# Router with tokens as the moving operand, selection ahead of the split tokens, and the expert loop with its few-token part first, in a two-layer decoder trunk on one core

## The chip, the cores and the metric

The kernel runs on one core of a Trainium2 chip. The metric is device microseconds (us) of one execution; several executions are timed and the median is taken. All numbers on where time goes come from one profiled execution.

## The reference

Two layers; each has a mixer (sparse attention, pooling, stick-breaking attention, three gates) and a channel part. The channel part of layer 0 is a dense SwiGLU, that of layer 1 a mixture of eight SwiGLU experts, of which each of the 256 tokens takes two. The change touches the second one:

```python
def swiglu(x, w_gate, w_up, w_down):
    return (jax.nn.silu(x @ w_gate) * (x @ w_up)) @ w_down

def moe_swiglu(h, w_router, w_gate, w_up, w_down):
    xf = h.reshape(b * l, d)                       # 256 x 1024
    logits = (xf @ w_router).astype(jnp.float32)   # 256 x 8
    top_val, top_idx = lax.top_k(logits, TOP_K)    # TOP_K = 2
    probs = jax.nn.softmax(top_val, axis=-1)
    combine = jnp.sum(jax.nn.one_hot(top_idx, N_EXPERTS) * probs[..., None], axis=1)
    out = jnp.zeros_like(xf)
    for e in range(N_EXPERTS):                     # each expert 1024 -> 1408 -> 1024
        out = out + combine[:, e:e + 1] * swiglu(xf, w_gate[e], w_up[e], w_down[e])
    return out
```

Here `h` is the RMS-normed `x`, scaled and shifted per feature by a conditioning vector ("modulated").

## The kernel before

**Products.** TensorE (PE) takes float32 in two ways. Most products split both operands into a high and a low part (`wh`/`whx` and `wl` for weights, `hTh` and `hTl` for tokens) and sum three products of parts. ScalarE (ACT) makes a high part with a copy (L1278 for weights), VectorE (DVE) a low part with a subtraction (L583). The others take plain float32, and then each product is two instructions in the trace.

**Weights.** SyncE (SP) loads weights into a ring of six 1 MB slots in a fixed order; a slot is loaded again when PE has used what was in it.

**From the mixer to the router (layer 1).** DVE normalises `x` into `xn`, PE transposes it into banks 0 to 3 (L808), and DVE (banks 0 and 2, L1568) and ACT (banks 1 and 3, L1261) write the modulated tokens to `hraw`, features by tokens. ACT copies `hTh` from it (L1266) and DVE subtracts `hTl` (L1574). The router is 32 plain products on PE, with 128 tokens as the stationary operand and 8 columns of `wroute` moving. `route()` on DVE ranks the eight logits of a token, writes `picked` (L1779), then the softmax weights `comb`, which need an exponential from ACT. PE counts with five small products how many earlier tokens chose each expert; DVE turns that into `place_of`, then `tokens_of` (how many tokens each expert has) and a 0/1 matrix `sel` (`select`, L1803). `gather(0, 0)` on PE picks the tokens of expert 0 out of `xnh` and `xnl`, the two parts of `xn`; ACT modulates them (`gathered_raw`, L1293) and takes their high part (`gathered_high`, L1302), DVE their low part (`gathered_low`, L1849).

**The expert loop.** PE, ACT, DVE and SP each run a hardware loop over the eight experts. On PE a pass waits for the gathered tokens (`xg_ready`), transposes `sel` (L1226), reads `tokens_of[e]` and branches. An expert with over 128 tokens runs the part for many tokens, `unit("moe", e)`: all 256 tokens, 660 products of parts, and 32 more for `gather(e + 1, 0)` behind them. Another runs `few_tokens(e)`: only gathered tokens, 261 instructions of the matmul kind, in which the gather for the next expert stands in the middle and eight products with `selT` put the rows back at the end. In the program the many-token part stands first, the few-token part behind it, and the end of the loop behind that.

Of the kernel before, what the change touches and what calls it, by code (L numbers as in the profile page):

```python
# [22 lines left out]
P = 128  # L23
# [55 lines left out]
def build_trunk(nc, x_in, c, positions, w_ada, b_ada, norm_gains, w_in, g_kv_latent, w_uk, w_uv,  # L79
# [125 lines left out]
    for l in range(DEPTH):  # L205
# [52 lines left out]
        if l == 1:  # L258
            job(2, "route", l)
            job(2, "count", l)  # L260
# [15 lines left out]
    with ctx:  # L276
# [86 lines left out]
        bcol = sb("bcol", [P, DEPTH, 4, KD])  # L363
        modc = sb("modc", [P, DEPTH, 4, KD])
# [383 lines left out]
        def _(pe):  # L748
# [185 lines left out]
            def unit(name, e):  # L934
# [39 lines left out]
                def down(ch):  # L974
# [137 lines left out]
            for l in range(DEPTH):  # L1112
# [90 lines left out]
                else:  # L1203
                    wait_free(pe, "route", l)
                    for t in range(TT):
                        for k in range(KD):
                            wait_h(l, 1, k)
                            for i, h in enumerate(tokens(k, slice(t * P, (t + 1) * P))):
                                last = mm(bank("route", l)[:, t * E:(t + 1) * E], h.bitcast(F32), wroute[:, k, :], k == 0 and i == 0, k == KD - 1 and i == 1)
                    last.then_inc(full_of("route", l), 1)  # L1210
# [12 lines left out]
                    with pe.Fori(0, E) as e:  # L1223
# [14 lines left out]
        def _(act):  # L1238
# [15 lines left out]

            def modulate(name, l, which):

                for j in (1, 3):
                    wait_full(act, name, l, j)
                    for m in range(2):
                        k = 2 * j + m  # L1260
                        last = act.activation(hraw[:, j, m * T:(m + 1) * T], bank(name, l, j)[:, m * T:(m + 1) * T], ACT.Identity,  # L1261
                                              scale=modc[:, l, 2 * which + 1, k:k + 1], bias=modc[:, l, 2 * which, k:k + 1])
                    last.then_inc(free_of(name, l, j), 1)
                    for i in (j - 1, j):
                        wait_read(act, name, l, i)
                        act.activation(hTh[:, 2 * i:2 * i + 2, :].rearrange("p a t -> p (a t)"), hraw[:, i, :], ACT.Copy).then_inc(hT_high, 1)  # L1266
# [44 lines left out]
            def walk(name, e, few=False):  # L1311
# [48 lines left out]
            for l in range(DEPTH):  # L1360
# [128 lines left out]
                modulate("hT", l, 1)  # L1489
# [5 lines left out]
                else:  # L1495
                    for t in range(TT):
                        act.activation(xnh[:, t, :], xn[:, t, :], ACT.Copy).then_inc(xn_high, 1)
                    act.wait_ge(route_d, 1)
                    act.activation(rsm[:, 5, 0:TT], rsm[:, 4, 0:TT], ACT.Exp).then_inc(route_e, 1)

                    gathered_raw(0, 0)
                    gathered_high(0)
                    wait_read(act, "count", 1)
                    with act.Fori(0, E) as e:
                        act.wait_ge(sel_turned, e + 1)
                        act.activation(selT[:, :], ps[:, 3, 0:T], ACT.Copy).then_inc(selT_ready, 1)
                        with act.If(has_many(act, e)):
                            walk("moe", e)
                            gathered_raw(e + 1, 0)
                            gathered_high(e + 1)  # L1510
                            stand_in(act, [(few_high, 2)])
                        with act.Else():
                            walk("moe", e, few=True)
# [14 lines left out]
        def _(dve):  # L1528
# [32 lines left out]
            def modulate(name, l, which):  # L1561

                dve.wait_ge(mod_ready, 2 * l + which + 1)
                for j in (0, 2):
# [5 lines left out]
                    last.then_inc(free_of(name, l, j), 1)  # L1570
                for j in range(4):
# [183 lines left out]
            def route():  # L1755

                wait_full(dve, "route", 1)
                lgt = rsm[:, 0, :]
# [333 lines left out]
```

## Time and profile before

| | |
|---|---|
| median of three runs | 1294.55 us (1291.41 to 1294.77) |
| the profiled execution's own time | 1292.73 us |
| its span | 1290.9 us |
| PE busy | 1133.0 us, 88% of the span |
| DVE, ACT, POOL busy | 820.0, 662.3, 259.2 us |
| chain that ended last, by engine | PE 60%, DVE 12%, DMA 12% |

Busy time is counted per engine over the span; 1.8 us of the execution lie outside the span. In rows of single instructions the columns are: start, duration, engine, line, operation, tile written and tiles read, shapes, count, and in brackets the idle time just before with what ended it. `PEld` is the load of PE's stationary operand. Line numbers are those of the kernel before.

### The profile page before, as it was taken

The page shows a single profiled execution, that of the slowest core. Times are in us where ns is not written, and L with a number is a line of the kernel's source. Part 1 is how long each engine was busy: PE and PEld are TensorE (multiplying, and loading weights), DVE is VectorE, ACT ScalarE, POOL GpSimd, SP SyncE. Part 2 cuts the span into 40 slices and gives each one's busy share as a digit, 9 for nine tenths or more (in the row PEclk, how much of TensorE's full clock was granted, in tenths as well). Part 3 has the DMA queues.
Part 4 walks back from the last instruction along what each step waited for, and adds up shares of the span by engine and source line. Part 5 has one row for each costly group of instructions (what it writes and reads, how often), then busy time and mean ns, then how long its engine had stood idle before and what let it go on. Part 6 is the DMA issues. An engine that isn't in the chain of part 4 may idle for free.

```text
span 1290.9 us, 17986 instructions
## 1 busy us (share of the span) xinstructions
PE 1133.0 (88%) x6966; PEld 1011.4 (78%) x6967; DVE 820.0 (64%) x934; ACT 662.3 (51%) x715; POOL 259.2 (20%) x202
## 2 busy tenths in 40 slices
PE   2689899968998898699999956999969999999996
PEld 2679788857986887589899755899958788887885
DVE  5794856475485647540724373766447979879796
ACT  2434665153133223434665254754447877878774
POOL 0559555210000000287564200000000000000000
PEclk9989999989898899789999966999979999999998
DMA  9797555146676768354433422875648989989892
GB/s 339 227 353 247 196 195 211 67 172 238 234 275 222 261 224 288 102 196 148 131 116 113 148 81 82 295 261 163 212 159 302 340 312 319 333 293 345 311 326 81
DMA packets 142173, 287.87 MB, mean 223 GB/s; under 512 B 9988, under 2 KB 69532, under 8 KB 141852
## 3 DMA queue, kind: packets, MB, share of 16 engines
q1 hardware_dynamic: 138716, 285.60, 63.7%
q8 instruction: 49, 0.80, 0.3%
q0 software_dynamic: 304, 1.05, 0.3%
q10 hardware_dynamic: 3088, 0.28, 0.2%
q14 instruction: 16, 0.13, 0.0%
HBM read 285.86 MB, written 1.05 MB: 222 GB/s over the span
## 4 chain that ended last, share of the span: by engine, by line
PE 60%; DVE 12%; DMA 12%; issue 6%; ACT 5%; POOL 2%; SPq 1%; POOLq 0%; DVEq 0%; ACTq 0%
PE ps L750 59%; DMA ring<-in_w_gate_moe 3%; DMA ring<-in_w_in 3%; POOL wl L583 2%; DMA ring<-in_w_gate_dense 2%; DVE acc L1594 2%; DMA ring<-in_w_ada 1%; DMA ring<-in_w_down_dense 1%; ACT wh L1278 1%; DVE wl L583 1%; DMA ring<-in_w_out 1%; ACT whx L1278 1%; DVE x L1745 1%; DMA ring<-in_w_up_dense 1%; ACT xn L1463 1%
## 5 line engine op out<-in xcount | busy, mean ns | idle before, releaser
L1278 ACT ACTIVATE wh<-ring 128x2048 fp32r<-128x2048 f32 (+2 forms) x138 | 252.2, 1833 | 194.8 <-DMA ring<-in_w_in 56.9
L583 POOL TENSOR_TENSOR wl<-ring,wh 128x512 fp32r<-128x512 f32 (+1 forms) x192 | 253.4, 1352 | 479.1 <-ACT wh L1278 448.8
L750 PE MATMUL ps<-hTh,wl 128*128 128x256 f32 x976 | 275.8, 283 | 0.0
L583 DVE TENSOR_TENSOR wl<-ring,whx 128x2048 fp32r<-128x2048 f32 (+2 forms) x90 | 182.0, 2048 | 96.9 <-ACT whx L1278 96.9
L583 DVE TENSOR_TENSOR wl<-ring,wh 128x2048 fp32r<-128x2048 f32 (+1 forms) x90 | 193.1, 2168 | 60.1 <-ACT wh L1278 60.1
L750 PE MATMUL ps<-hTh,wh 128*128 128x256 f32 x760 | 215.4, 283 | 2.4 <-DVE hTl L1574 1.9
L750 PE MATMUL ps<-hTl,wh 128*128 128x256 f32 x760 | 212.3, 279 | 0.0
L1278 ACT ACTIVATE whx<-ring 128x2048 fp32r<-128x2048 f32 (+2 forms) x90 | 154.3, 1723 | 105.7 <-DMA ring<-in_w_gate_dense 59.3
L750 PEld LDWEIGHTS ps<-hTh,wl 128*128 128x128 f32 x976 | 189.1, 194 | 0.0
L750 PEld LDWEIGHTS ps<-hTh,wh 128*128 128x128 f32 x760 | 144.8, 191 | 6.0 <-issue 5.5
L750 PEld LDWEIGHTS ps<-hTl,wh 128*128 128x128 f32 x760 | 144.7, 190 | 0.1
L750 PE MATMUL ps<-wl,xgh 128*128 128x512 f32 (+1 forms) x336 | 126.8, 377 | 0.0
L1594 DVE SCALAR_TENSOR_TENSOR acc<-ring,cond,acc 128x1024 f32<-128x1024 f32 x84 | 116.9, 1391 | 5.7 <-DMA ring<-in_w_ada 3.6
L750 PE MATMUL ps<-wl,hidh 128*128 128x512 f32 x286 | 113.7, 398 | 0.0
L750 PE MATMUL ps<-wh,hTh 128*128 128x256 f32 (+2 forms) x256 | 83.3, 325 | 22.2 <-DVE hTl L1574 9.7
L750 PE MATMUL ps<-whx,hidh 128*128 128x512 f32 x182 | 73.9, 406 | 9.8 <-DVE wl L583 9.8
L750 PE MATMUL ps<-wl,hTh 128*128 128x256 f32 (+2 forms) x256 | 82.4, 322 | 0.0
L750 PE MATMUL ps<-wh,hTl 128*128 128x256 f32 (+2 forms) x256 | 82.3, 322 | 0.0
L750 PE MATMUL ps<-wh,xgh 128*128 128x512 f32 (+1 forms) x196 | 77.2, 394 | 5.4 <-DVE wl L583 4.4
L750 PE MATMUL ps<-wh,xgl 128*128 128x512 f32 (+1 forms) x196 | 74.8, 382 | 0.0
L750 PEld LDWEIGHTS ps<-wh,hTh 128*128 128x128 f32 x256 | 51.9, 203 | 27.8 <-issue 14.2
L750 PE MATMUL ps<-whx,hidl 128*128 128x512 f32 x182 | 72.8, 400 | 0.0
(243 smaller groups left out, 2036.5 us busy)
## 6 DMA issues: line engine op xcount, KB each, us to landing
ring<-in_w_ada SPq DMA_DIRECT2D x48, 1024.0 KB, 6.7
ring<-in_w_down_moe SPq DMA_DIRECT2D x40, 1024.0 KB, 5.0
ring<-in_w_in SPq DMA_DIRECT2D x38, 1024.0 KB, 5.1
ring<-in_w_gate_moe SPq DMA_DIRECT2D x32, 1024.0 KB, 7.5
ring<-in_w_up_moe SPq DMA_DIRECT2D x32, 1024.0 KB, 7.1
ring<-in_w_gate_moe SPq DMA_DIRECT2D x16, 768.0 KB, 4.6
ring<-in_w_up_moe SPq DMA_DIRECT2D x16, 768.0 KB, 4.5
ring<-in_w_down_dense SPq DMA_DIRECT2D x10, 1024.0 KB, 7.5
```

The source lines that it names most:

```text
L583: last = eng.tensor_tensor(low_of(key)[:, c], ring[:, slot(key), c], high_of(key)[:, c].bitcast(F32), ALU.subtract)
L750: return pe.matmul(o, a, b, start=start, stop=stop, **kw)
L1278: act.activation(high_of(key), ring[:, slot(key), 0:width(key)], ACT.Copy).then_inc(high, 1)
L1463: last = act.activation(s, s, ACT.Exp, bias=nmax[:, l, t, i:i + 1], accum_out=psum_exp[:, l, t, i:i + 1])
L1594: last = dve.scalar_tensor_tensor(out=o, in0=w[:, kk, :], scalar=cond[:, k:k + 1], in1=o, op0=ALU.mult, op1=ALU.add)
L1745: dve.scalar_tensor_tensor(out=x[:, t, :], in0=resid[:, t, :], scalar=rstd[:, n, t:t + 1], in1=x[:, t, :], op0=ALU.mult, op1=ALU.add).then ...
```

## The change

The router takes `wroute` as the stationary operand and 256 tokens of the unsplit `hraw` as the moving one: eight plain products into an 8 by 256 result, which DVE copies to `lgT` (a piece of the tile `rot`) and PE turns with two transposes. So it needs `hraw`, not `hTh` and `hTl`. ACT copies `xnh` ahead of the modulation instead of behind the weights. DVE makes `xnl` first, then routes; it places and selects before it makes `hTl`, the low part of a weight slot and the softmax weights. ACT waits for all of `hTl` before it writes gathered tokens, which lie over `hraw`.

In the many-token part the gather for the next expert stands ahead of the last down projection, and ACT modulates its result there. In the loop of PE, ACT and DVE the few-token part stands first and the many-token part behind it.

```diff
+        lgT = rot[:, :, :].rearrange("p a b -> p (a b)")[0:E, 0:T]
...
-        def has_many(eng, e):
-            return eng.value_load(tokens_of[0:1, bass.ds(e, 1)], min_val=0, max_val=T) > P
+        def has_few(eng, e):
+            return eng.value_load(tokens_of[0:1, bass.ds(e, 1)], min_val=0, max_val=T) <= P
...
+                    if name == "moe":
+                        pe.wait_ge(sig_done, count(un, NCH, NCH))
+                        gather(e + 1, 0)
                     for key in halves:
                         wait_split(pe, key, e)
...
                     wait_free(pe, "route", l)
+                    for k in range(KD):
+                        wait_read(pe, "hT", l, k // 2)
+                        last = mm(bank("route", l)[0:E, 0:T], wroute[:, k, :], hraw[:, k // 2, (k % 2) * T:(k % 2 + 1) * T], k == 0, k == KD - 1)
+                    last.then_inc(full_of("route", l), 1)
+                    wait_read(pe, "route", l)
+                    wait_free(pe, "route_turned", l)
                     for t in range(TT):
-                        for k in range(KD):
-                            wait_h(l, 1, k)
-                            for i, h in enumerate(tokens(k, slice(t * P, (t + 1) * P))):
-                                last = mm(bank("route", l)[:, t * E:(t + 1) * E], h.bitcast(F32), wroute[:, k, :], k == 0 and i == 0, k == KD - 1 and i == 1)
-                    last.then_inc(full_of("route", l), 1)
+                        last = pe.transpose(bank("route_turned", l)[:, t * E:(t + 1) * E], lgT[:, t * P:(t + 1) * P], ident[0:E, 0:E])
+                    last.then_inc(full_of("route_turned", l), 1)
...
-                        with pe.If(has_many(pe, e)):
+                        with pe.If(has_few(pe, e)):
+                            few_tokens(e)
+                        with pe.Else():
                             unit("moe", e)
-                            gather(e + 1, 0)
                             pe.wait_ge(full[7], e + MOE_FIRST[7] + 1)
                             stand_in(pe, [(few_turned, NCH), (few_sum, 2)])
-                        with pe.Else():
-                            few_tokens(e)
...
+                    if name == "moe" and not few and (kind, ch, h) == ("down", NCH - 1, 1):
+                        gathered_raw(e + 1, 0)
+                        gathered_high(e + 1)
...
+                    for t in range(TT):
+                        act.wait_ge(xn_done, TT * (2 * l + 1) + t + 1)
+                        act.activation(xnh[:, t, :], xn[:, t, :], ACT.Copy).then_inc(xn_high, 1)
+                    for j in (1, 3):
+                        modulated("hT", l, 1, j)
+                    for i in range(4):
+                        modulated_high("hT", l, i)
...
+                    act.wait_ge(hT_low, 16)
                     gathered_raw(0, 0)
                     gathered_high(0)
```

On PE, between the transposes of `xn` and the counts, the order before was the following; the second and third rows alternate 16 times, and `ps` is the accumulator memory.

```order
L808 MATMUL ps<-cst,xn 128x128 x16
L750 MATMUL ps<-wroute,hTh 128x8
L750 MATMUL ps<-wroute,hTl 128x8
...
L750 MATMUL ps<-picked,cst 128x8 x5
L750 MATMUL ps<-sel,xnh 128x128
```

In the changed kernel PE has in the same place (`big` holds `hraw`, `rot` holds `lgT`):

```order
L810 MATMUL ps<-cst,xn 128x128 x16
L752 MATMUL ps<-big,wroute 8x256 x8
L1217 MATMUL ps<-cst,rot 128x8 x2
L752 MATMUL ps<-picked,cst 128x8 x5
L752 MATMUL ps<-sel,xnh 128x128
```

Thirty-two products with 8 moving columns became eight with 256, and two transposes are new.

On DVE, from `picked` to the end of the stage before the loop, the order before was:

```order
L1779 TENSOR_TENSOR picked<-rsm 128x16
...
L1782 TENSOR_TENSOR rsm<-multi 128x2
L1785 TENSOR_SCALAR rsm<-rsm 128x2
...
L1791 TENSOR_TENSOR comb<-multi 128x16
L1796 SCALAR_TENSOR_TENSOR place_of<-ps,picked 128x2x8
L1797 TENSOR_SCALAR place_of<-place_of 128x2x8
L1798 CAST tokens_of<-ps 128x8
L1803 TENSOR_SCALAR sel<-cst,place_of 128x128 x2
L1849 TENSOR_TENSOR xgl<-big,xgh 128x512 x2
L583 TENSOR_TENSOR wl<-ring,wh 128x2048
```

and in the changed kernel:

```order
L1808 TENSOR_TENSOR picked<-rsm 128x16
...
L1811 TENSOR_TENSOR rsm<-multi 128x2
L1815 SCALAR_TENSOR_TENSOR place_of<-ps,picked 128x2x8
L1816 TENSOR_SCALAR place_of<-place_of 128x2x8
L1835 TENSOR_SCALAR sel<-cst,place_of 128x128 x2
L1818 CAST tokens_of<-ps 128x8
L1601 TENSOR_TENSOR hTl<-big,hTh 128x512 x4
L585 TENSOR_TENSOR wl<-ring,wh 128x2048
L1823 TENSOR_SCALAR rsm<-rsm 128x2
...
L1829 TENSOR_TENSOR comb<-multi 128x16
L1881 TENSOR_TENSOR xgl<-big,xgh 128x512 x2
```

The four `hTl` and one `wl` moved from ahead of the router to behind the selection, with the softmax weights.

On PE the loop's rows before were the following: its head, the branch, the first row of the many-token part, the branch at that part's end, the first row of the few-token part, and the loop's end.

```order
L1226 MATMUL ps<-cst,sel 128x128 x2
...
L1228 COMPARE_AND_BRANCH
...
L750 MATMUL ps<-hTh,wh 128x256
...
L1228 UNCONDITIONAL_BRANCH
...
L750 MATMUL ps<-wh,xgh 128x512
...
L1223 COMPARE_AND_BRANCH
```

In the changed kernel they are:

```order
L1234 MATMUL ps<-cst,sel 128x128 x2
...
L1236 COMPARE_AND_BRANCH
...
L752 MATMUL ps<-wh,xgh 128x512
...
L1236 UNCONDITIONAL_BRANCH
...
L752 MATMUL ps<-hTh,wh 128x256
...
L1231 COMPARE_AND_BRANCH
```

So the pass that jumps over the other part into its own is now the many-token one, and the pass that jumps over the other part to the loop's end is the few-token one.

## Rows read from the trace of the kernel before

**Rows 1.** The page: the span, and PE's instruction queue (packets, MB, share).

```profile
span 1290.9 us, 17986 instructions
q8 instruction: 49, 0.80, 0.3%
```

**Rows 2.** Stretches: us; PE, PEld, DVE, ACT, POOL busy (count); PE clock, DMA share, GB/s.

```profile
776.20:783.40 7.20, 7.06 (x32) 6.90 (x32) 0.00 (x0) 0.03 (x1) 0.00 (x0) 0.50 0.00 0
848.50:942.60 94.10, 94.10 (x695) 88.44 (x693) 47.10 (x31) 39.19 (x27) 0.00 (x0) 1.00 0.58 191
942.60:953.80 11.20, 0.69 (x3) 0.29 (x2) 6.63 (x10) 7.40 (x13) 0.00 (x0) 0.57 0.34 114
1063.00:1117.10 54.10, 52.86 (x265) 44.95 (x263) 45.83 (x35) 42.16 (x40) 0.00 (x0) 1.00 0.91 322
```

**Rows 3.** The chain of waits from router to first expert: start, us, what.

```profile
757.88 12.28 PE ps L750 x64
...
770.25 0.19 DVE rsm L1759
...
772.61 2.31 PE ps L750 x10
...
775.45 0.18 DVE tokens_of L1798
...
775.65 0.49 DVE sel L1803 x2
...
776.28 7.07 PE ps L750 x32
...
783.37 2.90 ACT big L1293 x8
```

**Rows 4.** Timeline around the modulation, ACT and DVE.

```profile
752.35 1.89 ACT L1278 ACTIVATE wh<-ring 128x2048 fp32r<-128x2048 f32 x1
...
755.05 1.90 DVE L1568 TENSOR_SCALAR big<-ps,modc 128x256 f32<-128x256 f32 x4 [0.86 <-PE ps L808]
755.47 1.02 ACT L1261 ACTIVATE big<-ps,modc 128x256 f32<-128x256 f32 x2 [1.23 <-PE ps L808]
```

**Rows 5.** Groups by shape: prices of operations like the new ones (count, busy, mean ns).

```profile
L1497 ACT ACTIVATE xnh<-xn 128x1024 fp32r<-128x1024 f32 x2 | 2.0, 1058 | 0.0
L750 PE MATMUL ps<-yaT,ring 128*128 128x256 f32 x96 | 21.0, 379 | 0.0
L1957 DVE COPY ycT<-ps 128x256 f32<-128x256 f32 x4 | 1.7, 414 | 0.0
```

**Rows 6.** Timeline: start of expert 0 on PE, and a low part on DVE.

```profile
738.40 2.29 DVE L583 TENSOR_TENSOR wl<-ring,wh 128x2048 fp32r<-128x2048 f32 x1 [14.15 <-ACT wh L1278]
...
788.17 0.69 PE L1226 MATMUL ps<-cst,sel 128*128 128x128 f32 x2 [4.83 <-DVE xgl L1849]
793.27 0.79 PE L750 MATMUL ps<-wh,xgh 128*128 128x512 f32 x1 [4.41 <-DVE wl L583]
```

**Rows 7.** DMA queues in 786 to 794, 848 to 942, 942 to 954, and 954 to 1290.

```profile
q8 instruction: 2, 0.03, 2.1%
...
q8 instruction: 5, 0.08, 0.3%
...
q8 instruction: 5, 0.08, 4.5%
...
q1 hardware_dynamic: 44142, 98.56, 83.9%
```

**Rows 8.** Timeline from expert 1 (many tokens) to expert 2, DVE and PE.

```profile
946.09 1.29 DVE L1849 TENSOR_TENSOR xgl<-big,xgh 128x512 fp32r<-128x512 f32 x2 [16.63 <-ACT xgh L1302]
...
952.48 0.68 PE L1226 MATMUL ps<-cst,sel 128*128 128x128 f32 x2 [9.87 <-issue]
953.82 0.79 PE L750 MATMUL ps<-wh,xgh 128*128 128x512 f32 x1 [0.65 <-issue]
```

**Rows 9.** Timeline from expert 2 to expert 3 on PE, both with few tokens.

```profile
1008.60 0.38 PE L1226 MATMUL ps<-cst,sel 128*128 128x128 f32 x2
1009.31 0.49 PE L750 MATMUL ps<-wh,xgh 128*128 128x512 f32 x1 [0.32 <-issue]
```

**Rows 10.** Timeline of PE behind an idle of 4.18 us, in layer 0.

```profile
515.61 0.77 PE L750 MATMUL ps<-whx,hidh 128*128 128x512 f32 x1 [4.18 <-DVE wl L583]
...
520.43 0.57 PE L750 MATMUL ps<-whx,hidl 128*128 128x512 f32 x1
520.85 0.40 PE L750 MATMUL ps<-whx,hidh 128*128 128x512 f32 x1
521.08 0.40 PE L750 MATMUL ps<-wl,hidh 128*128 128x512 f32 x1
```

More of the change, by code:

```diff
@@ L1253, in root, with modulated, modulated_high @@
                 act.activation(guess[:, n, t:t + tiles], var[:, n, t:t + tiles], ACT.Sqrt).then_inc(guess_done, tiles)
+            def modulated(name, l, which, j):
+                wait_full(act, name, l, j)
+                for m in range(2):
+                    k = 2 * j + m
+                    last = act.activation(hraw[:, j, m * T:(m + 1) * T], bank(name, l, j)[:, m * T:(m + 1) * T], ACT.Identity,
+                                          scale=modc[:, l, 2 * which + 1, k:k + 1], bias=modc[:, l, 2 * which, k:k + 1])
+                last.then_inc(free_of(name, l, j), 1)
+            def modulated_high(name, l, i):
+                wait_read(act, name, l, i)
+                act.activation(hTh[:, 2 * i:2 * i + 2, :].rearrange("p a t -> p (a t)"), hraw[:, i, :], ACT.Copy).then_inc(hT_high, 1)
             def modulate(name, l, which):
                 for j in (1, 3):
[L1258 to L1263, printed above, removed]
+                    modulated(name, l, which, j)
                     for i in (j - 1, j):
-                        wait_read(act, name, l, i)
-                        act.activation(hTh[:, 2 * i:2 * i + 2, :].rearrange("p a t -> p (a t)"), hraw[:, i, :], ACT.Copy).then_inc(hT_high, 1)
+                        modulated_high(name, l, i)
             def high_part(key, e=0, after_expert=False):
@@ L1559, in normalize_x, with modulated @@
                     dve.tensor_scalar(xn[:, t, :], x[:, t, :], rstd[:, n, t:t + 1], None, ALU.mult).then_inc(xn_done, 1)
-            def modulate(name, l, which):
+            def modulated(name, l, which):
                 dve.wait_ge(mod_ready, 2 * l + which + 1)
@@ L1570, in modulate, with modulated_low @@
                     last.then_inc(free_of(name, l, j), 1)
+            def modulated_low(l, which):
                 for j in range(4):
@@ L1782, in route @@
                 dve.tensor_tensor(rsm[:, 4, 0:TT], vals[:, 1, :], vals[:, 0, :], ALU.subtract).then_inc(route_d, 1)
+                wait_full(dve, "count", 1)
+                before = bank("count", 1)[:, 0:TT * E].rearrange("p (t e) -> p t e", t=TT)
+                own = place_of[:, :, 0:E]
+                link(dve.scalar_tensor_tensor(out=own, in0=before, scalar=1.0, in1=picked[:, :, :], op0=ALU.add, op1=ALU.mult))
+                link(dve.tensor_scalar(own, own, -1.0, None, ALU.add))
+                select(0)
+                dve.tensor_copy(tokens_of[:, :], bank("count", 1)[:, 2 * E:3 * E]).then_inc(free_of("count", 1), 1)
+                modulated_low(1, 1)
+                lower_part(dve, "vector", ("gate", "moe", 0, 1))
                 dve.wait_ge(route_e, 1)
@@ L2063, in _ @@
                             low_next(e, 1)
+                        with dve.Else():
+                            low_moe(4, e)
+                            low_moe(5, e)
+                            hidden(un, 0)
+                            low_moe(6, e)
+                            hidden_low(un, 0)
+                            low_moe(7, e)
+                            low_moe(8, e)
+                            low_moe(9, e)
+                            hidden(un, 1)
+                            low_moe(10, e)
+                            hidden_low(un, 1)
+                            low_moe(11, e)
+                            low_moe(12, e)
+                            low_moe(13, e)
+                            low_moe(14, e)
+                            low_moe(15, e)
+                            hidden(un, 2)
+                            low_moe(16, e)
+                            hidden_low(un, 2)
+                            low_moe(17, e)
+                            low_next(e, 0, 1)
+                            gathered_low(e + 1)
+                            stand_in(dve, [(few_yg, 2)])
                         low_next(e, 2)
```

64 lines of the change are left out of this document (18 added, 46 removed).

## The prediction

> **What bounds the kernel now.** I read the stretches first. In a pass of the expert loop with few tokens PE is busy for 52.86 of 54.10 us at full clock, and in the second pass, with many tokens, for all of 94.10 [rows 2]. So from the first expert product on, PE sets the pace: what makes the first product earlier, or shortens a gap of PE between passes, comes off the end one for one. DMA is busy for 0.91 of a few-token pass [rows 2], close behind PE, but no PE wait in the loop names it.
>
> Second, the chain of waits ahead of the loop. It goes through PE alone for 12.28 us (the 64 router instructions), then through DVE's ranking, PE's counts (2.31), DVE's placing and selecting, PE's gather (7.07) and ACT's modulation of gathered tokens [rows 3]. During the gather PE is granted half clock, 0.50, that is 1.2 of 2.4 GHz [rows 2].
>
> Third, the gaps of PE inside the loop. There are two large ones. Ahead of the first product of expert 0 PE idles 4.41 us; the profile names a low part of DVE as releaser, but that product needs only the low part of the first gate half, made at 738.40 [rows 6]. Its true neighbour is the instruction queue: two q8 packets lie in 786 to 794, each about 16 KB (0.80 MB in 49 [rows 1, 7]). PE has just branched over the many-token part. The other gap is 9.87 us behind expert 1, with "issue" as its releaser; the gathered tokens are ready at 947.38 (946.09 + 1.29), yet PE starts at 952.48 [rows 8]. Five q8 packets lie in 942 to 954 [rows 7]. There PE jumps over the few-token part to the loop's end and from there back to its start. From 954 on no q8 packet appears at all [rows 7], and a few-token pass follows another with 0.32 us of idle, though it takes both branches [rows 9]. So PE keeps some instructions: a jump into kept ones is nearly free, and one into others costs 4.4 to 4.9 us (4.41, and 9.87 for two).
>
> **The change part by part.**
>
> *Router.* The router now needs `hraw`. DVE has its tiles 0 and 2 at 756.0 and 756.95 (755.05 plus a half and the whole of 1.90), as before [rows 4]. ACT is free at 752.35 + 1.89 = 754.24, makes `xnh` first (two at 1.0 us [rows 5]), and then its two tiles at 1.02 us each [rows 4, 5], ready at 757.3 and 758.3, against 756.5 and 758.4 before. A plain product with 256 moving columns is two instructions of 0.219 us (21.0 us in 96 [rows 5]), 0.44 together and 3.5 for eight. Waiting for tiles in order, PE has two products done by 757.1, four by 758.2, six by 759.1 and the last by 760.0. The copy to `lgT` is priced at 0.4 by a copy of 256 columns from PSUM (0.414 [rows 5]), the two transposes at 0.7 by those of `sel` at half clock [rows 6]; with hand-overs the copy of 128 by 16 starts at about 761.3 instead of 770.25 [rows 3]. That is 9.0 us. DVE's `xnl` ends at 759.4, under the router. `select` ahead of `tokens_of` gives 0.2 (775.65 minus 775.45 [rows 3]). Ranking, counts, gather and modulation keep their durations. What DVE puts off (four `hTl`, a 2.3 us weight slot, the softmax weights, together about 6.5 us) lies under the 7.07 + 2.9 us of gather and modulation [rows 3]; if that cover were gone, it would cost what sticks out. Three waits are new. ACT waits for all of `hTl`, with the modulation of gathered tokens queued behind it; that ends some 3 us after `select`, 4 us ahead of the gather's end. DVE waits for PE's last transpose before `xnl`, which DVE's own modulation, reading those banks until 756.95, has outlasted. PE waits for the last gate activation of a many-token pass ahead of the moved gather, which the two products with hidden units before it already needed. Sum: 9.2. Bounds: 5 if the half clock begins before the router's eight products end (they then cost up to 3.5 more), 12.7 if the gather keeps full clock (3.5 less).
>
> *Start of expert 0.* PE falls through into the few-token part. 4.41 becomes about 0.5 (0.32 and 0.65 [rows 8, 9]): 3.9 us.
>
> *End of expert 0.* Here is a cost that the diff doesn't show. The few-token part used to run into the loop's end; now it has to jump over the many-token part, to instructions that were never loaded. Nothing queues behind it but PE itself: its transposes, then ACT's and DVE's turns. The gap is bounded by 0.3 [rows 9] and 4.9; I take 4.0, since the eight products with `selT` may still run while the fetch begins. An idle of that length also drops the clock. Behind one of 4.18 us products stay 0.43 us apart until 520.85 and then 0.23 [rows 10]: 12 products in 5.24 us instead of 2.8, 2.4 lost. I take 2.0. Sum: minus 6.0, between 0 and minus 7.3.
>
> *End of expert 1.* The many-token part now runs into the loop's end; one jump is left, back to the loop's start, which five packets of many-token code [rows 7] will have pushed out. The gap of 11.2 us between the passes [rows 2] becomes 4.9 + 0.7 + 0.65 = 6.2: 5.0 us won, between 0 and 10. The gather moves 32 instructions ahead inside PE's own work, which costs nothing there and makes the tokens ready under the last down projection, some 8 us earlier. That in itself is worth little: with one jump PE would be back at about 947.5, just when the tokens were ready before.
>
> *Later passes.* The third pass ends with the same jump as the first. Whether the loop's end is still kept is open. Kept must be at least the loop start and few-token part, about six packets with what is read ahead, both before and after. If the part that was used longest ago is dropped, the loop's end, used behind expert 1, survives; if the part loaded first is dropped, it is gone and costs another 6.0, once. The trace fits both. I take 0.
>
> The Trainium skill, page "Runtime: NRT & Kernel Launch", section "Instruction fetch mechanics", says that instructions are refilled in blocks of 16 KiB, 256 instructions, into a first-in-first-out store of 128 KiB on PE. The packets' size agrees; a strict first-in-first-out order would make the sum 6.0 smaller.
>
> Sum: 9.2 + 3.9 - 6.0 + 5.0 + 0 = 12.1. The profiled execution took 1292.73 us (span 1290.9 and 1.8 around it), so 1280.6; it lies 1.8 under the median of 1294.55 and inside the runs' range. I forecast 1281.
>
> **The rivals.**
>
> *The third pass pays as well* (loaded first, dropped first): 1280.6 + 6.0 = 1286.6. For it: the loop's end is loaded once, early, and then five or more packets follow. Against: none that I can name. Chance 0.27.
>
> *The jumps at the end of few-token passes are hidden* by the eight products ahead of them, or the clock holds: 1280.6 - 6.0 = 1274.6. For it: 0.32 us in [rows 9]. Against: there the target was kept, and the 32 gather products ahead of the 9.87 us gap hid nothing. Chance 0.13.
>
> *Every few-token pass pays*, and the kernel is slower. If PE keeps fewer packets than one round of loop start, few-token part and far-off loop end needs, the jumps at the end of passes 1 and 3 to 7 cost 6.0 each, 36 against 18.1 won: 1292.7 + 18 = 1311. It decides from the fourth such jump on. Against it: the round needs no more packets than before, when none was loaded after 954 [rows 7]. Chance 0.06. The same page and section of the skill also speaks of only two blocks, and says that a taken branch to a block outside this window forces a fetch; by that rule this rival would be the forecast. [Rows 7] and [rows 9] disagree, since both branches of a few-token pass were taken there without a packet.
>
> *The change does nothing measurable.* The PE gaps are not instruction fetches and stay where they are, and new waits between PE, DVE and PE in the router eat half of 9.2: 3 to 5 us are left, about 1289. For it: the profile names DVE, not a fetch. Chance 0.09.
>
> **How the numbers follow.** The likeliest is the sum, 0.45. From the rivals' ends 1274.6 and 1286.6 and the bounds of the router term (3.5 less, 4.2 more), I give 1273 to 1289, which leaves out the slower case and part of the last. Runs of this kernel differ by some 0.3%, 3.9 us, about what a measurement can tell from no change; faster by more than that means under 1290.7. The first three cases and a part of the last give 0.89 faster; the last gives 0.05 for the same; the fourth 0.06 slower.
>
> **What would show it.** Right: in the profile after, the copy of 128 by 16 near 761, the first expert product near 780 with under 1 us of idle; PE idle of about 4 us with a q8 packet between expert 0 and 1; about 5 us behind expert 1 instead of 9.87; nothing of the kind from the third or fourth pass on. Wrong: a router that ends behind 763, a first gather that is not at half clock, q8 packets in every pass, or PE waits in the loop that name a weight transfer because the passes start closer to the load.

## The result and the profile after

The changed kernel took 1288.2 us in the median of 20 runs (1283.1 to 1291.1), the kernel before 1294.8 us in 20 runs beside it (1288.6 to 1302.1): ratio 0.995, interval 0.9936 to 0.9963, so 6.6 us less (4.8 to 8.3). The forecast was 12 less. The profiled execution of the changed kernel took 1289.1 us, with a span of 1287.3; that of before had a span of 1290.9. The two profiles thus differ by 3.6 us and the medians by 6.6; the 20 executions of the changed kernel spread over 8 us and those of before over 13.5, so a profile tells where time goes and the medians tell how much.

To compare profiles I start the clock at the first transpose of `xn` on PE, which stood at 752.20 before and 751.07 after. "Gap" below always runs from the start of the last product of one pass to the first product of the next; the expectations count from that product's end, 0.3 to 0.6 us later. The forecast's 2.0 us for the clock behind expert 0 stand in the row of expert 1.

| stretch of PE, us | before | after | gain | forecast |
|---|---|---|---|---|
| first transpose of `xn` to first expert product | 41.07 | 29.54 | 11.5 | 13.1 |
| expert 0 (few tokens) to its last row | 54.97 | 55.32 | -0.35 | 0 |
| gap behind expert 0 | 0.49 | 6.87 | -6.4 | -4.0 |
| expert 1 (many tokens) to its last row | 93.60 | 98.18 | -4.6 | -2.0 |
| gap behind expert 1 | 11.49 | 8.11 | 3.4 | 5.0 |
| experts 2 to 7, to the last row of PE | 324.43 | 325.53 | -1.1 | 0 |
| sum | 526.05 | 523.55 | 2.5 | 12.1 |

The other 1.1 us of the 3.6 lie ahead of the first transpose, where nothing was changed.

The router and the selection, in the timeline after, on PE and DVE (start, duration, engine, line, operation, idle before with its releaser); they answer to [rows 3, 4, 6]:

```profile
755.88 5.71 PE L752 MATMUL ps<-big,wroute 128*8 128x256 f32 x16 [0.79 <-DVE big L1592]
...
761.70 0.41 DVE L1785 COPY rot<-ps 8x256 f32<-8x256 f32 x1 [3.60 <-PE ps L752]
...
762.26 0.26 PE L1217 MATMUL ps<-cst,rot 8*128 8x8 f32 x2 [0.67 <-DVE rot L1785]
762.55 0.17 DVE L1788 COPY rsm<-ps 128x16 f32<-128x16 f32 x1 [0.44 <-PE ps L1217]
...
764.91 1.28 PE L752 MATMUL ps<-picked,cst 128*128 128x8 f32 x10 [2.39 <-DVE picked L1808]
...
766.65 0.48 DVE L1835 TENSOR_SCALAR sel<-cst,place_of 128x128 fp32r<-128x128 f32 x2
...
767.12 2.49 DVE L1601 TENSOR_TENSOR hTl<-big,hTh 128x512 fp32r<-128x512 f32 x4
769.52 2.29 DVE L585 TENSOR_TENSOR wl<-ring,wh 128x2048 fp32r<-128x2048 f32 x1
...
780.61 0.79 PE L752 MATMUL ps<-wh,xgh 128*128 128x512 f32 x1 [0.62 <-issue]
```

Sixteen instructions in place of 64 take 5.71 us instead of 12.28, and DVE's put-off work (767.12 to 772.9) lies under the gather. The 4.41 us of idle ahead of the first product are gone.

The ends of experts 0, 1 and 2 on PE, which answer to [rows 8, 9]:

```profile
835.93 0.39 PE L752 MATMUL ps<-ygl,selT 128*128 128x512 f32 x1
841.53 0.69 PE L1234 MATMUL ps<-cst,sel 128*128 128x128 f32 x2 [5.21 <-issue]
842.80 0.58 PE L752 MATMUL ps<-hTh,wh 128*128 128x256 f32 x1 [0.58 <-issue]
...
940.98 0.39 PE L752 MATMUL ps<-whx,hidl 128*128 128x512 f32 x1
948.01 0.68 PE L1234 MATMUL ps<-cst,sel 128*128 128x128 f32 x2 [6.64 <-issue]
949.09 0.79 PE L752 MATMUL ps<-wh,xgh 128*128 128x512 f32 x1 [0.39 <-issue]
...
1004.76 0.40 PE L752 MATMUL ps<-ygl,selT 128*128 128x512 f32 x1
1005.00 0.38 PE L1234 MATMUL ps<-cst,sel 128*128 128x128 f32 x2
1005.55 0.50 PE L752 MATMUL ps<-wh,xgh 128*128 128x512 f32 x1 [0.17 <-issue]
```

Behind expert 0 PE waits 5.21 us for nothing the profile names, behind expert 1 6.64 us, and behind expert 2 not at all. Stretches of the same trace (us; PE, PEld, DVE, ACT and POOL busy; granted clock, DMA share, GB/s):

```profile
755.00:762.00 7.00, 5.81 (x17) 1.81 (x16) 3.40 (x6) 7.00 (x11) 0.00 (x0) 0.63 0.00 0
767.20:774.40 7.20, 7.06 (x32) 6.90 (x32) 5.54 (x12) 0.00 (x0) 0.00 (x0) 0.50 0.01 2
...
842.80:846.00 3.20, 3.20 (x15) 3.20 (x16) 3.04 (x3) 1.91 (x1) 0.00 (x0) 0.50 0.00 0
846.00:848.00 2.00, 2.00 (x11) 2.00 (x11) 1.50 (x1) 0.00 (x0) 0.00 (x0) 0.50 0.00 0
848.00:850.00 2.00, 2.00 (x16) 2.00 (x15) 0.00 (x0) 0.00 (x0) 0.00 (x0) 0.78 0.00 0
```

The many-token pass begins at half clock, until 848.9. And the instruction queue of PE in 836 to 842, 941 to 949 and 949 to 1287 (packets, MB, share), which answers to [rows 7]:

```profile
q8 instruction: 1, 0.02, 1.1%
...
q8 instruction: 2, 0.03, 1.5%
...
q8 instruction: 2, 0.03, 0.0%
```

In the gap behind expert 0 one packet starts at 838.4, in the idle, and a second at 842.2, outside the stretch shown and just ahead of the first product; in the gap behind expert 1 two start, at 945.4 and 948.5, where five lay before. The last two come inside the third pass, at 975.4 and 1001.3, and none delays PE; none comes after.

### The profile page after: what moved, and what is told of

It is laid out like the page before. It is cut to its first block, busy times and chain, and to the rows that moved or that the text cites. A ratio compares the mean times of both kernels' runs of the same rounds, so it can differ in the third digit from the quotient of the medians.

```text
span 1287.3 us, 17915 instructions
## 1 busy us (share of the span) xinstructions
PE 1132.9 (88%) x6920; PEld 1006.5 (78%) x6921; DVE 823.4 (64%) x935; ACT 662.0 (51%) x715; POOL 258.6 (20%) x202
## 4 chain that ended last, share of the span: by engine, by line
PE 62%; DMA 13%; DVE 10%; issue 6%; ACT 5%; POOL 3%; SPq 1%; POOLq 0%; ACTq 0%; DVEq 0%
PE ps L752 60%; DMA ring<-in_w_gate_moe 3%; DMA ring<-in_w_in 3%; POOL wl L585 3%; DMA ring<-in_w_gate_dense 2%; DVE acc L1621 2%; DMA ring<-in_w_out 1%; DMA ring<-in_w_ada 1%; ACT wh L1293 1%; DMA ring<-in_w_down_dense 1%; ACT whx L1293 1%; DVE x L1772 1%; DVE wl L585 1%; DMA ring<-in_w_up_dense 1%; ACT xn L1481 1%
## 5 line engine op out<-in xcount | busy, mean ns | idle before, releaser
L752 PE MATMUL ps<-hTh,wl 128*128 128x256 f32 x976 | 278.6, 285 | 0.0
```

Of the source, the lines that this page charges most:

```text
L752: return pe.matmul(o, a, b, start=start, stop=stop, **kw)
```

## The experiments

Each ran in five rounds beside the kernel before, which took 1295.1 to 1295.9 us in the medians of these sessions. The kernels differ from the changed kernel in the loop's order, in where the gather for expert 2 stands ("early", ahead of the last down projection; "late", behind it), and in the router.

**Router, old loop order, early gather.**

```diff
-                        with pe.If(has_few(pe, e)):
-                            few_tokens(e)
-                        with pe.Else():
+                        with pe.If(has_many(pe, e)):
                             unit("moe", e)
...
+                        with pe.Else():
+                            few_tokens(e)
```

> The changed kernel with the loop's old order: the many-token part first on PE, ACT and DVE. Router, selection order and the early gather stay. Theory (the new order costs more at the end of expert 0 than it saves): the idle of 5.2 us behind expert 0 and the half clock after it are gone, the 4.4 us ahead of expert 0 are back, and the gap behind expert 1 is near 10 us again; net 3 to 5 us under the changed kernel, about 1284 against 1288. Rival (the order is neutral or helps and the router won less than thought): 1288 to 1291.

1288.8 us (1283.7 to 1295.3), ratio 0.9954 (0.9922 to 0.9985): what the changed kernel reaches, without its loop order. The 3 to 5 us less that the theory gave to the old order were not there. First product 32.02 us after the first transpose, 9.05 less than before, with 4.17 us of idle ahead of it; no gap behind expert 0 (0.61 us). On PE behind expert 1:

```profile
933.74 0.39 PE L752 MATMUL ps<-whx,hidl 128*128 128x512 f32 x1
945.43 0.68 PE L1234 MATMUL ps<-cst,sel 128*128 128x128 f32 x2 [11.31 <-issue]
946.70 0.79 PE L752 MATMUL ps<-wh,xgh 128*128 128x512 f32 x1 [0.58 <-issue]
```

The gap is 12.96 us, longer than the 11.49 of before, though the tokens for expert 2 were ready early.

**Loop order alone.** The kernel before, with few tokens first on PE, ACT and DVE.

```diff
-                        with pe.If(has_many(pe, e)):
+                        with pe.If(has_few(pe, e)):
+                            few_tokens(e)
+                        with pe.Else():
                             unit("moe", e)
                             gather(e + 1, 0)
...
-                        with pe.Else():
-                            few_tokens(e)
```

> The kernel before with the loop's new order alone: few-token part first, old router, old place of the gather. Theory: 3 to 4 us slower than before, about 1298 against 1294.8: PE idle ahead of expert 0 under 1 us instead of 4.4, about 5 us of idle and half clock behind expert 0, 6 to 7 us behind expert 1. Rival (the order is the part that wins): 1290 to 1292.

1298.1 us (1292.2 to 1303.5), ratio 1.0001 (0.9971 to 1.0032). Expert 0 starts 3.7 us earlier (37.36 us after the first transpose); the gap behind it is 6.97, with 2.9 us more lost in the many-token pass (96.46 instead of 93.60); the gap behind expert 1 is 6.19, 5.3 shorter. 3.7 - 6.5 - 2.9 + 5.3 = -0.4: by the profiles the order pays for itself and no more. The theory's loss of 3 to 4 us does not show in the ratio; its interval, some 4 us to either side, excludes neither such a loss nor a small gain.

**The changed kernel with the late gather.**

```diff
-                    if name == "moe":
-                        pe.wait_ge(sig_done, count(un, NCH, NCH))
-                        gather(e + 1, 0)
...
                             unit("moe", e)
+                            gather(e + 1, 0)
```

> The changed kernel with the many-token part's gather back behind its last down projection, and ACT's work on it behind the part. Theory (behind expert 1 PE is held by its own jump, longer than the tokens take): within 1 us of the changed kernel, the gap behind expert 1 still 6 to 7 us. Rival (the early gather is what made that gap shorter): 3 to 5 us slower, gap near 10.

1289.5 us (1284.2 to 1294.7), ratio 0.9947 (0.9919 to 0.9974), not to be told from the changed kernel by time. Its gaps on PE:

```profile
835.54 0.40 PE L752 MATMUL ps<-ygl,selT 128*128 128x512 f32 x1
842.35 0.69 PE L1231 MATMUL ps<-cst,sel 128*128 128x128 f32 x2 [6.41 <-issue]
843.70 0.58 PE L752 MATMUL ps<-hTh,wh 128*128 128x256 f32 x1 [0.66 <-issue]
...
939.88 0.27 PE L752 MATMUL ps<-sel,xnl 128*128 128x128 f32 x1
944.99 0.69 PE L1231 MATMUL ps<-cst,sel 128*128 128x128 f32 x2 [4.83 <-DVE xgl L1878]
946.05 0.79 PE L752 MATMUL ps<-wh,xgh 128*128 128x512 f32 x1 [0.38 <-issue]
```

Behind expert 1 the releaser is now `xgl`, the tokens, and the gap is 6.17 us, 1.9 shorter than with the early gather (8.11). So the early gather did not help here; by the profiles it cost. The jump's fetch and the gather's wait lie side by side in the late form, and in the early form the jump stands alone at 6.64.

**Old loop order, early gather, PE's branch first.** PE branches ahead of its wait for gathered tokens and its transposes of `sel`, which stand in both parts.

```diff
                     with pe.Fori(0, E) as e:
-                        pe.wait_ge(xg_ready, e + 1)
-                        for t in range(TT):
-                            last = pe.transpose(ps[:, 3, t * P:(t + 1) * P], sel[:, t, :].bitcast(F32), ident)
-                        last.then_inc(sel_turned, 1)
                         with pe.If(has_many(pe, e)):
+                            turn_selection(e)
                             unit("moe", e)
...
                         with pe.Else():
+                            turn_selection(e)
                             few_tokens(e)
```

> The old loop order with the new router and the early gather, and on PE the branch moved ahead of the wait for gathered tokens and of the two transposes of the selection, which then stand in both parts. Theory (a jump to instructions not yet loaded is what costs, and it can pass under a wait): the 4.4 us ahead of expert 0 shrink to under 1, about 1280, 4 under the run with the old order alone. Rival (the idle ahead of expert 0 belongs to data or to the register read): no difference from that run.

1287.1 us (1282.1 to 1290.7), ratio 0.9927 (0.9896 to 0.9958). At the start of expert 0:

```profile
782.93 0.69 PE L1234 MATMUL ps<-cst,sel 128*128 128x128 f32 x2 [4.97 <-DVE xgl L1885]
783.27 0.77 PE L752 MATMUL ps<-wh,xgh 128*128 128x512 f32 x1
```

The first product follows its transposes at once, although PE jumps over the many-token part as before: it now jumps while it would wait for `xgl` anyway. The instruction queue agrees: its packets start at 776.1 and 779.1, inside that wait, where in the first experiment one started at 782.4, behind the transposes (at 780.35), and the first product stood at 785.22. First product at 26.50 us after the first transpose, no gap behind expert 0, and 13.4 behind expert 1. That is what the new loop order gains at expert 0, without its price. In time it is 3.5 us less than the first experiment by the two ratios, whose intervals overlap; the theory's 1280 us was not reached.

**The changed kernel with a short many-token part.** Products of the many-token part are left out, 120 staying of 692, so that the jump is short; the output is then incomplete, and only the gap behind expert 0 is read.

```diff
+                                if name == "moe":
+                                    if k in (0, KD - 1):
+                                        last = mm(o, wt[0][:, kk, r * P:(r + 1) * P], hTh[:, k, 0:T], ...)
+                                    continue
```

> The changed kernel with most of the many-token part's products left out (its gate and up projections keep only the high-by-high products of the first and last of the eight feature blocks, its down projection one product of three), so expert 1's part of the output is incomplete and the total time is not to be compared; what is read is the idle time of PE between expert 0 and the first row of expert 1. The loop's order, branches and waits are those of the changed kernel; only the distance that the few-token part jumps over shrinks, from some 1400 instruction rows to some 350. Theory (the 5.2 us behind expert 0 are a fetch of instructions that lie beyond what was read ahead): the idle ahead of the transposes of sel behind expert 0 falls under 1.5 us, with no half clock behind it, and the q8 packet near its start is gone or comes earlier. Rival 1 (the time is that of the taken branch and the loop's end themselves, whatever the distance): the idle stays at 4.5 to 5.5 us. Rival 2 (PE waits for the other engines, the rows with selT or the accumulation of the output): it stays at 4.5 to 5.5 us too, and the profile names an engine instead of issue.

On PE between expert 0 and 1:

```profile
834.53 0.40 PE L752 MATMUL ps<-ygl,selT 128*128 128x512 f32 x1
834.77 0.38 PE L1243 MATMUL ps<-cst,sel 128*128 128x128 f32 x2
835.83 1.21 PE L752 MATMUL ps<-hTh,wh 128*128 128x256 f32 x8 [0.68 <-issue]
```

No idle ahead of the transposes, where there were 5.21 us, and a gap of 1.30 instead of 6.87, with the same branches, waits and neighbours. So the amount of code that lies between makes the stall: it is a fetch of instructions. A queue packet still comes, at 837.9, where the theory had it gone or earlier; but PE is past its first products by then and doesn't wait for it. The two rivals, which left the idle at 4.5 to 5.5, are out.

**Old order, late gather, branch first, new router.** Against the run with the branch first:

```diff
                             turn_selection(e)
                             unit("moe", e)
+                            gather(e + 1, 0)
...
-                    if name == "moe" and not few and (kind, ch, h) == ("down", NCH - 1, 1):
-                        gathered_raw(e + 1, 0)
-                        gathered_high(e + 1)
```

> The new router and selection, the loop in its old order (many-token part first), the gather late as before, and PE's branch ahead of its wait for gathered tokens and its transposes of sel. Theory (the router's term is 9 us; the jump into the few-token part passes under the wait for the first gathered tokens, as in the run with the branch first; nothing is lost behind expert 0; behind expert 1 the late gather leaves the gap of the kernel before): first expert product 26 to 27 us after the first transpose of xn; no idle over 1 us behind expert 0; gap behind expert 1 of 10.5 to 11.5 us instead of the 13.0 of the early gather; from the first transpose of xn to the end 514 us, so 12 us under before: ratio 0.991 (0.988 to 0.993). Rival (the early gather made the gap behind expert 1 shorter, and 13.0 comes from the branch that stands first): gap of 13 us or more, 516 to 518 us, no better than the run with the early gather.

1281.6 us (1279.1 to 1282.4), ratio 0.9895 (0.9875 to 0.9914): the fastest of all, 13.5 us under the kernel before. First product at 28.01, no gap behind expert 0 (0.48), 9.59 behind expert 1, and 512.53 us from the first transpose to the last row, where before had 526.05. The first product missed its 26 to 27 by a microsecond, and the gap, 9.3 by the count of the expectation, was shorter than its 10.5 to 11.5; the rival (13 us from the branch) is refuted. Against the changed kernel, through the two ratios to before, it is some 7 us faster.

**Router alone.** Old order and late gather; against the run with router, old order and early gather:

```diff
                         with pe.If(has_many(pe, e)):
                             unit("moe", e)
+                            gather(e + 1, 0)
```

> The kernel before with the new router and selection alone: old loop order, late gather. Theory (three terms add up): the first expert product comes 31.5 to 32.5 us after the first transpose of xn (41.07 before), still with an idle of about 4.2 us ahead of it; no gap behind expert 0; the gap behind expert 1 is 11.2 us, as before; 517 to 518 us from the first transpose of xn to the end, 9 us under before, ratio 0.993 (0.990 to 0.996). Rival (the gap behind expert 1 grows by what was won, because it waits for weights or tokens at a fixed time): gap over 13 us, ratio 0.996 or more.

1285.3 us (1283.4 to 1287.2), ratio 0.9928 (0.9909 to 0.9947), 9.3 us less (6.9 to 11.8). First product at 32.34 with 3.93 us of idle ahead of it; 0.51 behind expert 0, 9.19 behind expert 1 (8.9 from the row's end, where 11.2 was expected). The time to the last row is 517.66. By its median it is faster than the changed kernel, with a part of its edits; the 2 to 3 us between them lie inside the intervals. On PE behind expert 1:

```profile
932.17 0.28 PE L752 MATMUL ps<-sel,xnl 128*128 128x128 f32 x1
940.11 0.68 PE L1231 MATMUL ps<-cst,sel 128*128 128x128 f32 x2 [7.66 <-issue]
941.36 0.79 PE L752 MATMUL ps<-wh,xgh 128*128 128x512 f32 x1 [0.56 <-issue]
```

**Products with tokens moving, DVE and ACT in the old order.** The eight products and two transposes alone; DVE keeps `hTl`, the weight slot and `xnl` ahead of the copy.

```diff
+                    for k in range(KD):
+                        wait_read(pe, "hT", l, k // 2)
+                        last = mm(bank("route", l)[0:E, 0:T], wroute[:, k, :], hraw[:, k // 2, (k % 2) * T:(k % 2 + 1) * T], k == 0, k == KD - 1)
...
-                modulate("hT", l, 1)
+                modulated("hT", l, 1)
+                modulated_low(l, 1)
```

> The kernel before with the router's eight products of moving tokens and the two transposes, but with ACT's and DVE's work in the old order (hTl, the low part of a weight slot and the low tokens ahead of the ranking, softmax weights ahead of the selection). Theory (the router's 9 us come from both edits, the products and DVE's order): PE's router rows take 4.5 to 6 us instead of 12.3, but the ranking cannot start before DVE has made four hTl, a weight slot's low part and xnl; the first expert product comes 3 to 5 us earlier than before, 36 to 38 us after the first transpose of xn; ratio 0.997 (0.994 to 1.000). Rival (the products alone bring it, DVE's order nothing): 8 to 9 us earlier, 32 to 33 us after the first transpose, ratio 0.993.

1293.1 us (1290.0 to 1298.1), ratio 0.9984 (0.9969 to 0.9998); first product at 37.94, 3.1 earlier than before. DVE, between the router's products (which PE ran from 755.26 in 3.62 us) and the copy to `lgT`:

```profile
757.23 1.29 DVE L1591 TENSOR_TENSOR hTl<-big,hTh 128x512 fp32r<-128x512 f32 x2 [0.65 <-ACT hTh L1272]
758.45 2.28 DVE L585 TENSOR_TENSOR wl<-ring,wh 128x2048 fp32r<-128x2048 f32 x1
762.39 2.36 DVE L2021 TENSOR_TENSOR xnl<-xn,xnh 128x1024 fp32r<-128x1024 f32 x2 [1.66 <-ACT xnh L1510]
...
764.81 0.41 DVE L1775 COPY rot<-ps 8x256 f32<-8x256 f32 x1
```

The logits lie there from 758.9 and DVE takes them at 764.8. Of the router's 9 us the products bring 3, the order of DVE's and ACT's work the other 6.

**The changed kernel again, and the run with the branch first again.** Same kernels, new executions, to see which numbers belong to the kernel.

> The changed kernel once more, on the chip beside the run with the branch first. In its first profile the products of the many-token part stood 0.1178 us apart up to about the 430th and 0.1133 from there on, 1.7 us in all, and the gap behind expert 1 was 7.72 us. Theory (the spacing belongs to an execution, not to the kernel; the gap belongs to the kernel): spacing free to come out at 0.1133, with a many-token pass of 96.5 to 97 us instead of 98.57; the gap behind expert 0 again 6.2 to 6.8 us, behind expert 1 again 7.3 to 8.1. Rival (the spacing belongs to where this kernel's instructions and tiles lie): 98.0 to 98.8 us again.

> The run with new router, old loop order, early gather and the branch first once more; its first profile had the 0.1178 us spacing in the many-token part with no half clock (pass of 95.84 us) and a gap of 13.0 us behind expert 1. Theory (spacing by execution): 93.9 us is as likely as 95.8. Rival (spacing by kernel): 95.6 to 96.0 again. The gap behind expert 1: 12.5 to 13.2 if it belongs to the early gather, 9 to 11 if it only scatters. Ratio to before 0.993 (0.990 to 0.996).

The changed kernel: 1288.4 us (1284.3 to 1290.7), ratio 0.994 (0.9919 to 0.9961). The branch-first kernel: 1287.9 us (1281.7 to 1289.3), ratio 0.993 (0.9903 to 0.9956). The gaps of the changed kernel, second execution:

```profile
835.82 0.63 PE L752 MATMUL ps<-ygl,selT 128*128 128x512 f32 x1
840.53 0.67 PE L1234 MATMUL ps<-cst,sel 128*128 128x128 f32 x2 [4.09 <-issue]
841.88 0.57 PE L752 MATMUL ps<-hTh,wh 128*128 128x256 f32 x1 [0.68 <-issue]
...
938.02 0.39 PE L752 MATMUL ps<-whx,hidl 128*128 128x512 f32 x1
944.71 0.68 PE L1234 MATMUL ps<-cst,sel 128*128 128x128 f32 x2 [6.30 <-issue]
945.88 0.79 PE L752 MATMUL ps<-wh,xgh 128*128 128x512 f32 x1 [0.49 <-issue]
```

6.06 and 7.86 us (5.43 and 7.47 from the end of the row, so the first is under the 6.2 expected): the gaps are the kernel's, with a scatter of about 1 us. The many-token pass took 96.14 instead of 98.18, and in the branch-first kernel 93.57 instead of 95.45. So 1.9 to 2.0 us of that pass belong to an execution and not to a kernel. The gap behind expert 1 in the branch-first kernel was 13.5 again (13.15 from the row's end), so its length comes with the early gather.

## Why the prediction was wrong

**Router: right in size.** The 9.2 us were measured as 9.05 and 8.7 in the profiles of the two runs with the new router and the old order, and as 9.3 in the time of the router alone. The changed kernel's first profile shows less: of its 11.5 us to the first product 3.8 are the start of expert 0, which leaves 7.7. There PE was still at half clock when the router began: 0.50 until 760.15 and 1.00 from there to 766.97. So the eight products took 5.71 us, and the counts then ran at full clock, 1.28 us instead of 2.31; in the second execution the two took 3.62 and 2.30. The working's lower bound had half clock under these products too, but by a fall before their end; what happened was a late rise, which cost 2.1 us and gave 1.0 back. The copy of 128 by 16 stands at 762.55 rather than 761.3. The cover of DVE's put-off work held: 767.12 to 772.9, ahead of the gather's end at 774.4.

**Start of expert 0: right.** 4.41 became 0.62 (forecast 0.5). The order alone gave 3.7 us.

**End of expert 0: the step that failed.** The forecast's words: "Sum: minus 6.0, between 0 and minus 7.3." Measured: 6.4 us of gap and 2.7 of half clock in the first execution, 9.1; 5.6 and 2.5, 8.1, in the second; 9.3 with the order alone; 10.3 with the late gather. All lie beyond the bound. The mechanism was right, as the short many-token part shows; the size was off in two places. First, the gap was priced by its idle alone (4.0 of 4.9). But the pass that starts behind the jump has to transpose `sel` (0.69 at half clock) and branch (0.58 of idle) before its first product: 5.21 + 0.69 + 0.58 = 6.48 from the end of the last row. The same working put exactly these two, 0.7 and 0.65, into the gap behind expert 1 and left them out here. Second, the idle was shortened because products with `selT` "may still run while the fetch begins"; they hid nothing. In the four executions the packet starts only after the last of these products has ended, 0.9, 2.1, 2.3 and 3.4 us behind it, and PE goes on 3.0 to 3.2 us after the packet's start, so the idle came to 4.09, 5.21, 5.31 and 6.41 us; why the packet starts sooner or later stays open. The half clock was the smaller miss: products stood 0.213 us apart until 848.9, 27 of them at 0.100 lost each, 2.7 us, where [rows 10] had shown 2.4 and the forecast took 2.0.

**End of expert 1: a third of it missing.** 5.0 forecast, 3.4 and 3.6 measured. The order alone, with the late gather, gave 5.3; the early gather took 1.8 back. All three are counted from the one profile of the kernel before, whose 11.49 us is the longest of four gaps with old order and late gather (the others 9.2 to 9.7); against those the order would win some 2 us less here. "That in itself is worth little", of the early gather, was the wrong sign. In the old order too the gap with the early gather was 13.0 to 13.5 in three executions and with the late one 9.2 to 11.5 in four. That PE, in the early form, has to finish its last down product before it may branch, while in the late form the branch is taken under the gather, would explain it: the code waits for the last bank (`full[7]`) ahead of the branch. The traces show a part of this. In all eleven executions with the whole many-token part the first packet behind expert 1 starts 3.7 to 4.2 us after the end of the last down product, whether the gather's 3.5 us of products stand behind that product or ahead of it. And in the old order PE is back at its transposes 11.3 to 12.8 us after that end with the early gather and 11.2 to 13.4 with the late one. So the late gather's work lies inside the stall, and the early one's is paid ahead of it. That the stall starts from the wait for `full[7]` stays argued, as no run took that wait away. The medians of the old order point the same way: ratios of 0.9954, 0.9927 and 0.993 with the early gather, 0.9928 and 0.9895 without, though intervals overlap.

**Later passes: right, for a reason only partly known.** The third pass paid nothing, in either execution of the changed kernel; the rival at 1286.6 fell by its mechanism, though its time was near. Two packets come in the third pass, without delay for PE. Whether the loop's end survived because it had been used, or because the read-ahead behind the many-token part brought it again, can't be told: packets don't say what they carry. The rival in which each few-token pass pays is refuted, and with it, for this loop, the two-block rule of the Trainium skill ("Runtime: NRT & Kernel Launch", section "Instruction fetch mechanics"): from 1001.3 on every pass took its branches without a packet. The same section of the Trainium skill says that a taken branch whose target is outside the window has to wait for a fetch. The run with the short part agrees: 0 us of idle against 5.21.

**Scatter.** The table has 3.3 us of loss that no term holds: 0.35 in expert 0, 1.9 in expert 1 beside the half clock, 1.1 in the later passes. The 1.9 are the spacing of products, which goes by execution; the rest was not traced to a cause. By terms, the account is: router 9.3 and order about 0 by the medians, early gather about -2 by the gaps of the profiles; sum 7, where 6.6 (4.8 to 8.3) were measured. Medians alone don't separate terms of 2 us here: the changed kernel with the late gather, 9 by these terms, showed 6.9 (3.4 to 10.5).

The forecast was thus wrong in what the loop's order is worth, above all through the end of expert 0: 2.9 (3.9 - 6.0 + 5.0) forecast, against -0.4 by the profile of the order alone and -1.9 and -0.7 by the two of the changed kernel, where the early gather's cost is in it. And it was wrong in the sign of the moved gather. The time came out inside the range all the same, near the rivals at 1286.6 and 1289, whose mechanisms were not at work.

## What to carry to other kernels

In this loop each first jump into code far ahead cost PE a fetch, 4 to 6 us of idle. Changing the order of the branches only moved that price. What saved it was to let the engine branch before it waits for its data, not after, so that both waits run at once. Price a stall by all that stands between the last product and the next one, the transposes and turns behind the jump and the half clock after it, and not by the idle alone. Moving work ahead to make its result early is worth something only where that result is what ends last. Here a fetch ran beside the late gather, so the work and the wait for its result were largely free, and moving the work ahead made them cost.

## What the runs showed that was not expected

A pass of products of 256 columns at full granted clock comes in two paces. In the branch-first kernel, the stretch of its many-token pass in the first and in the second execution:

```profile
839.40:935.30 95.90, 95.90 (x694) 89.95 (x693) 51.74 (x37) 46.17 (x39) 0.00 (x0) 1.00 0.53 175
```

```profile
841.30:935.30 94.00, 94.00 (x694) 88.20 (x693) 51.73 (x37) 46.32 (x39) 0.00 (x0) 1.00 0.54 180
```

Same rows, no idle, clock 1.00 in both, and 1.9 us apart; the products stand 0.1178 us apart in the one, up to about the 430th, and 0.1133 in the other. What sets the pace stays open.

A short stall can cost more than its length. In the second execution of the changed kernel, the end of the seventh pass on PE, and below it the row that the first execution has in the place of the first:

```profile
1219.04 0.50 PE L752 MATMUL ps<-ygh,selT 128*128 128x512 f32 x1 [2.46 <-DVE ygl L2071]
...
1221.42 0.63 PE L752 MATMUL ps<-ygh,selT 128*128 128x512 f32 x1
1221.85 0.63 PE L752 MATMUL ps<-ygl,selT 128*128 128x512 f32 x1
```

```profile
1219.46 0.50 PE L752 MATMUL ps<-ygh,selT 128*128 128x512 f32 x1 [1.46 <-DVE ygl L2071]
```

Behind 2.46 us of idle the last products stand 0.43 us apart, at half clock, where in the first execution, behind 1.46, they stood 0.23 apart; from its first product to that of the next pass this one took 56.5 us instead of 54.4. So 1.0 us more of idle went with 2.1 us more of time. It is not so each time: in the run of the changed kernel with the late gather, an idle of 2.07 us at the end of the third pass was followed by full clock.
